# 32 dot products of block 1 move from the first table build into the second half's heads

## The edit

Each head of the second half takes 32 dot products of block 1 instead of 24, so that the heads take all 128. The first build takes the first 32 of block 2 in place of the last 32 of block 1. Pass 0 takes 64 of block 2 (28 and 36 in its halves; 32 and 48 before), and the first half of pass 1 the last 32 (48 before). Block 2's choices and its rows of the residual (`load_picks(2)`, `load_h1(2)`, `raise_h1(2)`) move ahead of the first build, and the residual of block 1 is no longer raised there.

```diff
--- before.py
+++ after.py
@@ -72,8 +72,8 @@
 PICK_TILE = HALF_T // 2
 
 E_ROWS = 4
-E_HEAD, E_MID, E_OUT, E_PQ = 24, 8, 8, 8
-E_BESIDE = (1, 1, 1, 1, 1, 1, 1, 1, 1, 1, 1, 1, 3, 3, 3, 3)
+E_HEAD, E_MID, E_OUT, E_PQ = 32, 8, 8, 8
+E_BESIDE = (2, 1, 1, 2, 1, 1, 2, 1, 1, 2, 1, 1, 4, 4, 4, 4)
 G_MID = E_HEAD * NH // E_ROWS
 G_OUT = G_MID + E_MID * (D // P) // E_ROWS
 G_PQ = G_OUT + E_OUT * (D // P // 2) // E_ROWS
@@ -81,8 +81,9 @@
 S_OUT = E_MID * (D // P)
 S_PQ = S_OUT + E_OUT * (D // P // 2)
 assert S_PQ + E_PQ * (PH // 2) == SLOTS and sum(E_BESIDE) == E_HEAD
-FIRST_DOT = E_HEAD * NH
-BLOCK2_DOTS = (32, 80)
+assert E_HEAD * NH == SLOTS
+FIRST_DOTS = NTILE // 2
+BLOCK2_DOTS = (60, 96)
 HEAD_BLOCKS = (0, 2, 3)
 
 
@@ -582,7 +583,7 @@
             return w_raw[t], w_landed[t], 16 * (first_raw(hf) + KD + KD // 2 + half) + 16
 
         def dots_before(n, k):
-            return SLOTS * (n - 1) + k - FIRST_DOT
+            return SLOTS * (n - 2) + k
 
         def slot_of(n, k):
             return dots_before(n, k) % U_ROWS
@@ -622,7 +623,7 @@
 
             if n == 2:
                 if at_tile < -HALF_T:
-                    done = -(-BLOCK2_DOTS[0] * (at_tile + NTILE + 1) // HALF_T)
+                    done = FIRST_DOTS + -(-(BLOCK2_DOTS[0] - FIRST_DOTS) * (at_tile + NTILE + 1) // HALF_T)
                 elif at_tile < 0:
                     done = BLOCK2_DOTS[0] + -(-(BLOCK2_DOTS[1] - BLOCK2_DOTS[0]) * (at_tile + HALF_T + 1) // HALF_T)
                 else:
@@ -894,17 +895,15 @@
             sp.wait_ge(e_out, 32)
             load_picks(0)
             load_picks(1)
-            load_h1(1)
+            load_h1(2)
+            sp.wait_ge(key_ready, 1)
+            load_picks(2)
             for p in range(NBLK + 1):
                 for i in range(NTILE):
                     if p == 0 and i == 4:
-                        sp.wait_ge(turned, 1)
-                        load_picks(2)
-                        sp.wait_ge(h1_raised, 1)
-                        load_h1(2)
                         sp.dma_start(res2[:, :], h1_d[0]).then_inc(res2_in, 16)
                     if i == PICK_TILE + HALF_T and p + 3 < NBLK:
-                        sp.wait_ge(h1_raised, p + 2)
+                        sp.wait_ge(h1_raised, p + 1)
                         load_h1(p + 3)
                         if p >= 1:
                             sp.wait_ge(tk_out, late_stores(p))
@@ -987,9 +986,9 @@
                             u_rows(E_PQ * t // 4, E_PQ * (t + 1) // 4, G_PQ + E_PQ // E_ROWS * e, S_PQ + E_PQ * e, pidxe)
 
             pool.wait_ge(stage, 3 * boundary(1, 4))
-            for n in range(1, NBLK):
+            for n in range(2, NBLK):
                 pool.wait_ge(pk_in[n % 2], 32 * (n // 2) + 32)
-                for k in range(FIRST_DOT if n == 1 else 0, SLOTS):
+                for k in range(SLOTS):
                     pool.wait_ge(u_dots, dots_before(n, k) + 1)
                     pool.indirect_dma_start(
                         out=u_ring[:, slot_of(n, k), :], out_offset=None, in_=u_tab,
@@ -1361,7 +1360,7 @@
 
             def raise_h1(n):
 
-                pe.wait_ge(h1_in, 16 * n)
+                pe.wait_ge(h1_in, 16 * (n - 1))
                 for c in range(2):
                     last = pe.matmul(h1_up[:, c, :], ident[:, :], h1[:, HALF * c:HALF * c + HALF], start=True, stop=True)
                 last.then_inc(h1_raised, 1)
@@ -1428,11 +1427,9 @@
                 last.then_inc(split_used, 1)
 
             turn(0)
-            raise_h1(1)
+            raise_h1(2)
             for sub in range(NSUB):
                 pair(0, sub)
-            pe.wait_ge(u_dots, dots_before(2, 0) + U_ROWS)
-            raise_h1(2)
             for p in range(NBLK + 1):
                 for i in range(NTILE):
                     part = topk_at(p, i)
@@ -2394,8 +2391,8 @@
 
             def dot(n, k):
 
-                if k == (FIRST_DOT if n == 1 else 0):
-                    dve.wait_ge(h1_raised, n)
+                if k == 0:
+                    dve.wait_ge(h1_raised, n - 1)
                 dve.wait_ge(u_in[slot_of(n, k)], 16 * (dots_before(n, k) // U_ROWS) + 16)
                 dve.tensor_tensor_reduce(out=u_ring[:, slot_of(n, k), :], in0=u_ring[:, slot_of(n, k), :], in1=h1_up[:, :, :].rearrange("p c n -> p (c n)"),
                                          scale=1.0, scalar=0.0, op0=ALU.mult, op1=ALU.add, accum_out=coef_of(n)[:, k:k + 1]).then_inc(u_dots, 1)
@@ -2450,7 +2447,7 @@
             split_keys(0)
             for sub in range(NSUB):
                 hots(0, sub)
-                dot(1, FIRST_DOT + sub)
+                dot(2, sub)
             for p in range(NBLK + 1):
                 for i in range(NTILE):
                     if i >= HALF_T and p + 1 < NBLK:
```

## The program it belongs to

```python
n_blk = (b * s) // PEER_TOK_BLOCK            # 8 blocks of 128 tokens

def block(args):
    xt, it, gt = args
    act = jax.nn.gelu(jnp.einsum('td,ted->te', xt, u_tab[it]), approximate=False)
    return jnp.einsum('te,ted->td', gt * act, v_tab[it])
```

## Where the time went without the edit

| | |
|---|---|
| median of 3 runs | 4051.45 us (4048.8 to 4055.97) |
| the profiled execution | 4052.45 us |
| its span | 4050.6 us |
| TensorE busy | 3694.7 us, 91% |
| VectorE busy | 2655.6 us, 66% |
| GpSimd busy | 1577.4 us, 39% |
| moved by DMA | 1133.97 MB, 280 GB/s over the span |
| dot products of blocks 1 (from 96) to 7, L2400 | 800, 948.2 us on VectorE |
| dot products in the second half's stages, L2058 | 224 |

### Its profile

The page is one execution under the profiler, slowest core; times in us unless marked ns, Lnnn a source line. Parts: engine busy times, 40 slices in busy tenths (PEclk is TensorE's granted clock), DMA queues, the critical chain, the costliest instruction groups (busy, mean ns, idle before and its releaser), DMA issues.

```text
span 4050.6 us, 45984 instructions
## 1 busy us (share of the span) xinstructions
PE 3694.7 (91%) x14431; PEld 2458.7 (61%) x14431; DVE 2655.6 (66%) x5440; ACT 1235.9 (31%) x2640; POOL 1577.4 (39%) x1341
## 2 busy tenths in 40 slices
PE   6999989898888979867779999898999999999998
PEld 5778768677777768656444454453544545445763
DVE  1445542248777766666999889889877868743540
ACT  1333332222333232224342240330412404224530
POOL 2556534331222157655344443444444444410000
PEclk8999999999999989988889999999999999999999
DMA  7666633346777658878999999999999999963567
GB/s 244 202 226 221 214 101 96 98 154 238 240 222 233 221 183 261 276 237 316 320 379 400 380 394 377 375 378 376 399 401 392 401 410 397 396 256 127 185 204 268
DMA packets 506327, 1133.97 MB, mean 280 GB/s; under 512 B 41180, under 2 KB 250508, under 8 KB 505904
## 3 DMA queue, kind: packets, MB, share of 16 engines
q1 hardware_dynamic: 335120, 570.94, 40.5%
q0 software_dynamic: 147456, 536.94, 35.4%
q10 hardware_dynamic: 23584, 24.12, 1.7%
HBM read 1044.81 MB, written 89.41 MB: 280 GB/s over the span
## 4 chain that ended last, share of the span: by engine, by line
PE 34%; DVE 14%; DMA 3%; issue 2%; ACT 1%; DVEq 0%; ACTq 0%
PE ps L1391 27%; DVE u_ring L2400 5%; PE ps L1377 4%; PE ps L1423 2%; DMA u_ring<-in_peer_u,pidx 2%; DVE split_v L2447 1%; DMA v_ring<-in_peer_v 1%; ACT split_v L1847 1%; DVE hot L2392 1%; DVE hot L2393 1%; DVE inds_own L1961 0%; DVE got_own L2006 0%; DVE inds_own L1949 0%; DVE left_own L1952 0%; ACT split_c L1846 0%
## 5 line engine op out<-in xcount | busy, mean ns | idle before, releaser
L1391 PE MATMUL ps<-v_ring,table 128*128 128x512 f32 x3584 | 1593.0, 595 | 17.4 <-DMA v_ring<-in_peer_v 17.2
L994 POOL DMA_INDIRECT u_ring<-in_peer_u,pidx x800 | 775.1, 969 | 935.6 <-DVE coefe L2400 881.6
L1391 PEld LDWEIGHTS ps<-v_ring,table 128*128 128x128 f32 x3584 | 663.9, 191 | 772.9 <-issue 725.1
L2400 DVE CUSTOM_DVE_ANT_0 u_ring<-u_ring,h_up 128x1024 f32<-128x1024 f32 x800 | 948.2, 1217 | 137.4 <-DMA u_ring<-in_peer_u,pidx 126.5
L1053 PE MATMUL ps<-x_hi,w_hi 128*128 128x512 f32 x1280 | 516.8, 404 | 39.2 <-ACT w_hi L1499 23.6
L1056 PE MATMUL ps<-x_lo,w_hi 128*128 128x512 f32 x1280 | 506.7, 396 | 0.0
L1377 PEld LDWEIGHTS ps<-hot,hot 128*128 128x128 f32 x2048 | 282.2, 203 | 157.0 <-issue 111.1
L938 POOL TENSOR_TENSOR w_lo<-w_raw,w_hi 128x1024 fp32r<-128x1024 f32 x120 | 300.7, 2511 | 197.0 <-ACT w_hi L1499 192.2
L1815 ACT ACTIVATE table<-ps 128x512 f32<-128x512 f32 (+3 forms) x256 | 229.3, 896 | 435.8 <-PE ps L1377 435.8
L1803 ACT ACTIVATE hot<-hot,by_slot 128x128 f32<-128x128 f32 x1024 | 321.2, 388 | 75.7 <-DVE hot L2392 71.0
L959 POOL DMA_INDIRECT e_ring<-in_peer_u,icole x224 | 229.8, 1026 | 274.1 <-DVE dotse L2058 196.2
(11 more groups left out here) (326 smaller groups left out, 4184.7 us busy)
## 6 DMA issues: line engine op xcount, KB each, us to landing
v_ring<-in_peer_v SPq DMA_DIRECT2D x576, 512.0 KB, 6.8
w_raw<-in_w_in SPq DMA_DIRECT2D x88, 512.0 KB, 5.0
wh_d<-w_hi SPq DMA_DIRECT2D x56, 512.0 KB, 2.6
wl_d<-w_lo SPq DMA_DIRECT2D x56, 512.0 KB, 4.0
w_hi<-wh_d SPq DMA_DIRECT2D x56, 512.0 KB, 4.5
w_lo<-wl_d SPq DMA_DIRECT2D x56, 512.0 KB, 4.7
u_ring<-in_peer_u,pidx POOLq DMA_INDIRECT x800, 9.2
raw_mid<-in_w_branch SPq DMA_DIRECT2D x48, 256.0 KB, 3.3
```

What stands on the lines that cost most here:

```text
L994: pool.indirect_dma_start(out=u_ring[:, slot_of(n, k), :], out_offset=None, in_=u_tab, in_offset=bass.IndirectOffsetOnAxis(ap=pidx[n % 2][ ...
L1391: last = pe.matmul(ps[2 * (n % 2) + c][:, :], table[:, row_of(n, i1), :], v_ring[:, j % V_TILES, HALF * c:HALF * c + HALF], start=(n == p ...
L2400: dve.tensor_tensor_reduce(out=u_ring[:, slot_of(n, k), :], in0=u_ring[:, slot_of(n, k), :], in1=h1_up[:, :, :].rearrange("p c n -> p (c n)"),
```

## A guess before measuring

It took TensorE and VectorE to share the heads, DMA and VectorE to fill pass 0, and TensorE to limit pass 1's first half. Sum: 4051 + 16 + 4 - 30 = 4041 us, 8 times in 10 between 4018 and 4064 us.

## Measured

Slower: a run takes 0.65% more time than it did.

| | before | after |
|---|---|---|
| median | 4051.45 us (5 runs, 4042.63 to 4055.97) | 4081.04 us (5 runs, 4076.39 to 4081.64) |
| the profiled execution | 4052.45 us | 4081.64 us |
| its span | 4050.6 us | 4079.8 us |
| VectorE busy | 2655.6 us | 2660.6 us |

The ratio of after to before is 1.0065, with a 95% interval of 1.0053 to 1.0078: slower, by 30 us in the medians, where 10 us less were forecast.

A forecast was written before the change was run, and what follows sets the result against it.

The forecast's parts named there:

- 4 us of each 10 exposed in the heads: Second half's four heads: of about 10 us of added VectorE work per head, 4 us lengthen the head, +16 us.
- twelve of the new sixteen: Reason given for the heads' +16 us: twelve of sixteen new dot products sit in attention steps that TensorE waits for.
- The strongest way to the other side: Heads bound by VectorE's chain show all 39 us, pass 1 gives back only 3 us: 4072 us; slower by over 0.2%: 0.24.
- The start of the first build: First table build: its first gather needs block 2's choices, loadable only once block 0's keys are cast, +4 us.
- What goes out of pass 0: Pass 0: four dot products leave the first half, -5 us; twelve leave the second half, -14 us.
- What goes out of the first half of pass 1: First half of pass 1: sixteen dot products leave; TensorE is busy, partly stretched by waits for tiles, -11 us.
- the rival's 3 us: First half of pass 1, in the 4072 us case: bound by TensorE, pass 1 gives back only 3 us.
- The second half of pass 1: Second half of pass 1: forecast unchanged, 0 us.

## Looking back

### Why the prediction was wrong

The main cause is that the eight dot products added to each of the second half's heads could not run in VectorE's idle time there, as VectorE and TensorE wait for each other along a head and as the added ones need turns in a ring of four buffers. A head had 10.2 us more of VectorE's busy time than in a kernel with 24 dot products a head and the same build and passes, and it was 10.7 us longer. The four heads together cost 41.6 us of the 4081.0 us (with 24 a head, and the last 32 of block 1 left out, the kernel took 4039.4 us). The new build and passes gave back only some 11 us net of the kernel before's 4051 us.

**The step that failed: 4 us of each 10 exposed in the heads, +16 us.** It measured +41.6 us by that run and +46 us by the profiles of before and after, and two profiles of the same heads differ by some 4 us. The forecast read VectorE's busy share, 388 of 502 us, as room for three fifths of the added work. But the idle time was not free: of VectorE's 92.1 us of it in three heads before, 31.8 us were waits for TensorE and 19.9 us waits for gathers. An average misleads as well. Three heads of the first half, without dot products and top-k search, took 338.2 us with VectorE busy 177.1 us; three of the second took 392.7 us with 300.6 us. So the 123.5 us of work that were there already had come with 54.5 us of time, or 44%, but the next 10 us a head showed whole. The windows view of the kernel before, for three heads of the first half:

```profile
160.20:498.40 338.20, 320.28 (x1692) 269.06 (x1692) 177.11 (x177) 125.11 (x274) 195.17 (x84) 1.00 0.65 214
```

Three sides of the failed step were measured.

- Eight VectorE reductions a head of the same length (1.21 us each), without gathers, added to the heads with 24 dot products, cost 21.6 us, where VectorE's busy time rose by 8.8 us a head, 35 us in four. VectorE's waits for gathers fell from 7.3 to 3.8 us a head. So even work outside the ring of buffers showed to three fifths, not two.
- The turns of the eight added dot products in the ring of four buffers, without their gathers and with 64 of 1024 columns for VectorE to do, cost 17.5 us. VectorE was busy 2.3 us a head more and waited 9.5 us a head for the other gathers, 2.2 us more. In that kernel an added turn also leaves one of the four buffers without a gather, and the two were not told apart.
- With both, as in the change, the gather waits are 7.4 us a head beside 7.3 with 24. The two parts add up to 39.1 us, close to the 41.6 measured, within what the runs can tell. The transfers themselves hardly count: with the added gathers left out and their VectorE time kept it took 4079.6 us.

The forecast's reason was that "twelve of the new sixteen" stand in attention steps for which TensorE waits. The count is wrong: of the eight added to a head, four stand in its last four groups of dot products, where TensorE's wait for the logits lies. Half of TensorE's added idle time did appear there: that wait rose from 17.4 to 30.2 us in three heads, 12.8 of the 25.4 us by which its idle time grew. But the place does not decide how much it costs. With all eight at points where TensorE had not waited, that wait was back at 16.4 us, the waits for a copy that now came behind the added dot products rose from 8.0 to 25.5 us, and the kernel took 4076.1 us (4074.6 to 4081.2), which is not told apart from the 4081.0 (4076.4 to 4081.6).

The Trainium skill, "Perfetto Trace Analysis", Optimization Strategy, says that the same gap repeated on the engine that should be saturated can mean too few buffers for the next tile. The gather waits of VectorE, 10 in three heads before and 16 after, fit it. A deeper ring was not tried, so that it would have hidden the work is not shown.

**The strongest way to the other side came close, in part by luck.** It had the heads bound by VectorE's chain, so that all 39 us of added VectorE time show there, and ended at 4072 us, 9 us low; slower by over 0.2% was given a chance of 0.24. The size fits the 41.6 us, but not the mechanism by itself: VectorE time alone showed 21.6 of 35 us, and the turns in the ring, which it did not price, made up most of the rest.

**TensorE's clock.** For the same 1764 instructions in three heads TensorE was busy 359.1 us after and 349.3 before, at a granted clock of 0.90 instead of 0.93 of 2.4 GHz, and it idled more (68.8 us instead of 43.4). So 9.7 of the 35.2 us by which three heads grew are the same work of TensorE at the lower clock. One pair of stretches shows it: in the 11 us behind a wait of 3.43 us the clock was 0.75 after, and behind the same instruction's wait of 2.18 us it was 1.00 in the kernel with 24. No run holds the clock fixed, so what the heads would have cost without it stays open.

**The start of the first build: +4 us forecast, +2.6 us measured.** The forecast was that its first gather waits for block 2's choices, which can be loaded only once the keys of block 0 are cast. The cast ran at 1923.22 us and the load was issued at 1923.54; the first dot product starts 10.4 us behind the first step instead of 7.7. The mechanism held.

**What goes out of pass 0: -5 and -14 us forecast, -2.9 and -13.0 measured.** Four dot products left the first half, twelve the second. In the second half transfers ran at 407 GB/s before and 396 after, with the DMA share at 1.02 in both, so 6.3 MB less is about 16 us less, of which 13 showed. Held for the second half; the first gave a little over half.

**What goes out of the first half of pass 1: -11 us forecast, -3.0 measured.** Sixteen dot products left. TensorE was already busy 112.8 of 117.8 us there, and after it is busy 114.6 of 114.8. The forecast took part of that busy time for stretched waits that would go; it did not shrink. This is the second term that was mis-sized, and the rival's 3 us for it was right. The second half of pass 1, which was forecast unchanged, gave 4.5 us: TensorE's matrix work took 134.8 us instead of 138.8, at a granted clock of 1.00 instead of 0.97. All in all the build and the passes up to there gave back 20.8 us, where 26 us were forecast. The later stretch, whose work is unchanged, was 3.9 us longer in this pair of profiles, within the 1631.8 to 1638.4 us that it took in six more kernels.

### What to carry to other kernels

An engine's idle time is room for added work only where the work can run in it. Before filling a share of 77%, ask what ends each gap: here gaps that waited for a ring of buffers were filled by work outside that ring (7.3 to 3.8 us a head), and not by more turns through it (7.3 to 7.4). A share that showed on average, 44% here, does not price the next piece. And when a dot product moves from one stage to another, price both ends by the engine that sets the pace: here 1.22 us of VectorE each were paid in full in the heads, while the first half of pass 1 gave back 0.2 us for each that left, as TensorE was already busy 96% of it.

### What was not expected of the hardware

VectorE's dot product took 1.22 us over 128x1024 float32 in every kernel. The Trainium skill, "VectorE: DVE Perf Modes", the section on the TRN2 errata, gives (N + 151) / 0.96 ns for a float32 `tensor_tensor` add. Taken over to this fused multiply and sum it is an estimate, 1224 ns for N = 1024, and this case's median of 1217 ns agrees. What was not expected is how little of such an operation was its transfer: leaving out 32 gathers of 512 KB, 16.8 MB, moved the median by 1.5 us when their VectorE time stayed, in a stage whose DMA share was 0.72, and by 6.0 us when it did not. In both, one buffer of the ring went unused along with them, so these are not the price of the transfers alone.
